# Key pages of a paged cache loaded by quadrant of partitions

### Which function is being tuned?

```python
def reference(...):
    ...
    q, k, v, xl, gl = _split_proj(xs, w_in[l])
    k_past = cache_k[l, page_table].reshape(Bd, past, N_HEADS, 2, QK_DIM)
    v_past = cache_v[l, page_table].reshape(Bd, past, N_HEADS, V_DIM)
    o = _head_rmsnorm(_attn_sample(q, k, v, k_past, v_past, lam), subln_g[l], lam_init)
    ...
    xs = _layer_norm(DEEPNORM_ALPHA * xs + _merge(o, y_lru, w_out[l]), ln1_g[l], ln1_b[l])
    ...
    f = _hier_moe(tok, ...)          # 32 experts, top 2 inside a top-1 group
```

### What does the change do?

Each page is loaded by four transfers of 64 KB, one for each quadrant of 32 partitions, in the order 0, 2, 1, 3. All four raise the same semaphore by 16, so VectorE waits for 256 in place of 64 for each use of a buffer.

```diff
--- before.py
+++ after.py
@@ -396,7 +396,8 @@
                     sp.wait_ge(s_sc, last_in_buffer(b) + 1)
                 for g in range(NPG):
                     page = ck[bass.ds(at[g] * PAGE, PAGE), :].rearrange("(r q) c -> q r c", q=4)
-                    sp.dma_start(kbufs[KBUF[b]][:, g, :], page).then_inc(s_kin[KBUF[b]][g // 4], 16)
+                    for r in (0, 2, 1, 3):
+                        sp.dma_start(kbufs[KBUF[b]][32 * r:32 * r + 32, g, :], page[r]).then_inc(s_kin[KBUF[b]][g // 4], 16)
 
             wo = A["w_out"][0].rearrange("(k p) n -> p k n", p=P)
 
@@ -1609,7 +1610,7 @@
             def keys_turn(b, part):
 
                 if part % 2 == 0:
-                    dve.wait_ge(s_kin[KBUF[b]][part // 2], 64 * uses(b))
+                    dve.wait_ge(s_kin[KBUF[b]][part // 2], 256 * uses(b))
                 for g in range(2 * part, 2 * part + 2):
                     page = kbufs[KBUF[b]][:, g, :]
                     last = v.transpose(page, page)
```

### What did one profiled run look like?

The page is one execution under the profiler, slowest core; times in us unless marked ns, Lnnn a source line. Parts: engine busy times, 40 slices in busy tenths (PEclk is TensorE's granted clock), DMA queues, the critical chain, the costliest instruction groups (busy, mean ns, idle before and its releaser), DMA issues.

```text
span 781.3 us, 10448 instructions
## 1 busy us (share of the span) xinstructions
PE 598.8 (77%) x3908; PEld 375.4 (48%) x3908; DVE 281.8 (36%) x627; ACT 138.1 (18%) x308; POOL 109.2 (14%) x170
## 2 busy tenths in 40 slices
PE   6999999979965222464399978899989867687764
PEld 5777674556643111232154554565656544353321
DVE  1561394175567131132335656411111100111156
ACT  2001721253321300000010000111111111111122
POOL 5000000201163022020101010221212112010000
PEclk9999999999988665677789987999999999999987
DMA  9330203252164657352515989599999999999773
GB/s 256 134 109 2 106 0 135 71 202 102 59 207 156 221 193 204 144 177 105 189 40 211 409 324 388 203 399 417 415 415 417 416 416 419 415 417 417 281 264 121
DMA packets 53693, 186.94 MB, mean 239 GB/s; under 512 B 9251, under 2 KB 13347, under 8 KB 42898
## 3 DMA queue, kind: packets, MB, share of 16 engines
q1 hardware_dynamic: 42816, 151.96, 50.8%
q0 software_dynamic: 8512, 29.01, 10.7%
q10 hardware_dynamic: 2322, 5.41, 1.7%
HBM read 176.84 MB, written 18.42 MB: 250 GB/s over the span
## 4 chain that ended last, share of the span: by engine, by line
PE 43%; SPq 37%; DMA 8%; issue 5%; DVE 4%; ACT 2%; POOL 0%; POOLq 0%; ACTq 0%; DVEq 0%
SPq L399 17%; PE ps L790 11%; SPq L433 6%; SPq L430 6%; PE ps L1128 5%; PE ps L987 5%; PE ps L839 4%; SPq L429 4%; PE ps L804 4%; PE ps L1151 3%; DMA arena<-in_w_down_e_dram 3%; SPq L386 2%; DMA arena<-in_cache_k_dram 2%; DMA arena<-y_rows 1%; PE ps L1048 1%
## 5 line engine op out<-in xcount | busy, mean ns | idle before, releaser
L1128 PE MATMUL ps<-arena 128*64 128x256 f32 x1088 | 122.5, 380 | 18.2 <-DMA arena<-in_w_up_e_dram 17.4
L1128 PEld LDWEIGHTS ps<-arena 128*64 128x64 f32 x1088 | 87.9, 137 | 57.6 <-DMA arena<-in_w_up_e_dram 18.4
L790 PE MATMUL ps<-arena 128*128 128x288 f32 x352 | 85.9, 407 | 0.1
L1858 DVE TENSOR_TENSOR arena<-ps,arena 128x128 f32<-128x128 f32 x34 | 9.9, 291 | 204.2 <-ACT arena L1382 204.2
L1151 PE MATMUL ps<-arena 128*64 128x512 f32 x272 | 62.1, 597 | 23.2 <-DMA arena<-in_w_down_e_dram 11.1
L1615 DVE STREAM_TRANSPOSE arena<-arena 128x512 f32<-128x512 f32 x64 | 40.3, 681 | 104.3 <-DMA arena<-in_cache_k_dram 104.1
L790 PEld LDWEIGHTS ps<-arena 128*128 128x128 f32 x352 | 66.7, 190 | 18.8 <-issue 0.5
L987 PE MATMUL ps<-arena 128*128 128x512 f32 x128 | 58.3, 601 | 0.0
L935 PE MATMUL ps<-arena 128*128 128x8 f32 x16 | 4.0, 325 | 66.9 <-DVE arena L1657 66.9
L1151 PEld LDWEIGHTS ps<-arena 128*64 128x64 f32 x272 | 21.5, 136 | 53.0 <-issue 53.0
L690 POOL DMA_INDIRECT y_rows<-arena x17 | 17.2, 1014 | 171.4 <-ACT arena L1389 170.5
(11 more groups left out here) (342 smaller groups left out, 760.2 us busy)
## 6 DMA issues: line engine op xcount, KB each, us to landing
arena<-in_w_gate_e_dram SPq DMA_DIRECT2D x34, 1024.0 KB, 15.7
arena<-in_w_up_e_dram SPq DMA_DIRECT2D x34, 1024.0 KB, 23.4
arena<-in_w_down_e_dram SPq DMA_DIRECT2D x34, 1024.0 KB, 24.7
arena<-in_cache_k_dram SPq DMA_DIRECT2D x64, 256.0 KB
arena<-in_w_in_dram SPq DMA_DIRECT2D x4, 2048.0 KB, 8.6
arena<-in_w_out_dram SPq DMA_DIRECT2D x2, 2048.0 KB, 25.5
x_rows<-arena ACTq DMA_DIRECT2D x8, 512.0 KB, 11.6
arena<-y_rows SPq DMA_DIRECT2D x4, 1024.0 KB, 8.6
```

What stands on the lines that cost most here:

```text
L790: last = mm(ps[:, b + h, 0:HALF], win[n % 2][:, k, m * P:(m + 1) * P], xT[:, k, h * HALF:(h + 1) * HALF], start=k == 0, stop=k == KD - 1)
L1128: last = mm(ps[fh * 64:fh * 64 + 64, u, 0:256], xTm[:, k, u * CAP:(u + 1) * CAP], gu[:, :, k, fh * P:(fh + 1) * P], start=k == 0, stop=k = ...
```

### What were the times without the change?

| | |
|---|---|
| device time, median of 3 | 785.84 us |
| profiled execution, its own time | 783.12 us |
| its span | 781.3 us |
| busy in the span: PE, DVE, ACT, POOL | 598.8, 281.8, 138.1, 109.2 us |
| share of the chain that ended last: PE, SyncE's issues, DMA | 43%, 37%, 8% |
| of that, the key issues (L399) | 17% |
| wait of VectorE (L1615) for keys | 104.1 us in 11 waits |
| start of the first turn of a key page, of the last | 225.4 us, 399.7 us |
| 225 to 398 us: PE, DVE busy; granted clock; DMA | 77.11, 58.74 us; 0.70; share 0.51, 171 GB/s |
| 489 to 740 us: PE busy; granted clock; DMA | 208.39 us; 1.00; share 0.97, 390 GB/s |
| two key issues that follow one another | start at 242.20 (2.31 us long) and 244.70 us |

### What did the forecast say?

SyncE's issuing was to bound the keys: from 211.3 us, six groups of 20 us, five times 5.1, 2 and 3 us give 362 us, 36 us less; 785.8 minus 36 is 750 us, range 732 to 771 us.

### Faster or slower?

The edit saved 6.8% of the run time.

The changed kernel takes 731.68 us in the median of four runs (729.32 to 731.78) against 784.55 us for the kernel before, a ratio of 0.932 (95% interval 0.9288 to 0.9352): 52.9 us less. The profiled execution took 731.63 us, its span is 729.9 us against 781.3 us, 51.4 us less.

A forecast was written before the change was run, and what follows sets the result against it.

The forecast's parts named there:

- That the backlog would go: At SyncE's key issues: a quadrant's 32 rows spread over sixteen engines, so backlog and most of the landing time go.
- That issuing would set the pace of the keys: At SyncE's key loads: 256 transfers for 64 add issuing; the last key comes at 362 us instead of 397.6 us.
- The size of an issue: At SyncE's key issues: 0.62 us for each transfer with register work, 20 us a group of 32.
- That what follows shifts with the last key: Behind the last sample: the expert weights start earlier with the last key, 36 us less.
- That VectorE can follow, and that the buffers come free in time: In the stretch of key loads: VectorE, idle for 104.1 of 173 us, keeps pace, and buffers come free in time.
- The way to a slower kernel: At SyncE's key issues: each quadrant costs 0.95 us, a group 30 us against 28, about 798 us; slower had chance 0.05.

### Why was the prediction right in its mechanism and wrong in a size?

**The main cause.** Before the change, each key page was one transfer whose source was viewed as 4 quadrants of 32 rows, and only four of the sixteen DMA engines carried it: where keys load alone the kernel before ran at 101 to 107 GB/s with two tenths of the engines busy, and the backlog held SyncE 2.3 us at an issue in the median. With that one number set to 16 in the kernel before, still one transfer of 256 KB a page, the kernel took 701.29 us instead of 785.1 us; with 2 it took 935.56 us at 51 GB/s. The small packets of SyncE's queue count the engines: with 16 groups each of the 64 transfers has 12 more than before, with 2 groups 2 fewer, and 256 quadrants have 3840 more, as 16, 2 and 16 engines instead of 4 would give. A quadrant by itself has 32 rows as its outer dimension, so the change lifts the bound: 731.68 us.

That outer dimension is what the Trainium skill names, in "DMA: Bandwidth & Descriptors", section "Why a DMA increments its semaphore by 16 and not by 1": the number of engines is the largest one up to 16 that divides the size of the slowest dimension on both sides. The runs agree: 51 GB/s at 2 and 101 to 107 GB/s at 4, an eighth and a quarter of the 417 GB/s of the experts' weights, and the small packets count 2, 4 and 16.

**Where the time went.** The last four key pages are ready 55.2 us earlier. An undisturbed page was issued every 2.50 us before, and its four quadrants take 2.0 us now, which is at most 24 us for 48 pages (an estimate from these two spacings). The issues for the last six samples' keys took 142.7 us before and 105.1 us after, 37.6 us less, so a good part of it is something else: eight issues of 5.7 to 11.6 us are gone (the longest key issue is 2.36 us now). The two longest fell where the DMA moved 272 and 260 GB/s (273.0 to 284.0 and 307.0 to 318.7 us), so other data beside the keys; with 16 groups no key issue of these six samples took over 1.35 us. The two issues of the output weights took 5.9 us less, and from the end of the last issue to its pages it was 2.4 us instead of 11.7 us, 9.3 us less. The remaining 2.4 us are an earlier start and shorter gaps between the samples.

**That the backlog would go** (predicted): right. The median issue fell from 2286 to 316 ns, and the last four pages are there 2.7 us behind the start of the last issue (339.8 and 342.49 us), where it was 14.0 us before.

**That issuing would set the pace of the keys** (in the prediction's sum): right. With eight transfers of 32 KB a page in place of four of 64 KB the kernel took 847.5 us, issues still 316 ns each; with a single whole page at a time, in plain row order, 692.88 us with no wait for keys left. The changed kernel gains 53 us where the plain transfer gains 91 us.

**The size of an issue** (the step that failed; the mechanism held): the prediction took 0.62 us for each transfer with its register work, 20 us for a sample's 32, and put the last key at 362 us and the time at 750 us, in a range from 732 us. Measured: 0.32 us for the instruction and 0.50 us from one to the next where nothing holds it; 17.06 us for the 32 transfers of the fifth sample's keys, 0.53 us each. For the 192 transfers of the last six samples, 0.09 us less for each is 17 us of the 19.5 us by which the last key pages came earlier than forecast (342.5 us); the two issues of the output weights, 0.43 and 0.50 us instead of 1 us each, and 2.4 us of landing in place of 3, both forecast without a row behind them, give nearly another 2 us. The trace of the kernel before held the better figure: an issue of the experts' weights took 327 to 362 ns, and with the 0.19 us of register work between two issues that is 0.52 to 0.55 us. Rounding this up to 0.62 us had no row behind it, and the range was closed at 732 us although 0.50 us gave 728 us in the same text. The measured 731.68 us lies just outside. That it lies so near the edge is in part luck, as 4.9 us of the earlier keys were lost again behind them.

**That what follows shifts with the last key** (predicted): nearly. The last pages were ready 55.2 us earlier, the first issue of experts' weights came 50.3 us earlier. In between, matmuls of the output projection now stand in the way: eight of them run on TensorE from 345.87 us for 3.88 us, and around them VectorE waits for TensorE 2.21 us before 346.01 us (the value products) and 2.33 us before 349.90 us (the sums). At the same two places before, at 398.88 and 400.33 us, it waited for neither. That this is most of the 4.9 us is argued from the traces, not tried. From the experts' weights on the kernel is 1.1 us shorter.

**That VectorE can follow, and that the buffers come free in time** (predicted): right. VectorE still waits 38.3 us for keys, so it isn't what sets the pace, and the issues of the last three samples' keys follow each other with nothing between but the reading of page numbers: 96 issues take 61.11 us.

**The way to a slower kernel**, that each quadrant would cost 0.95 us and the kernel take 798 us, didn't come: it was 0.53 us. Its price was also misjudged. It set 30 us for a sample's keys against "today's 28", but 28.07 us was the longest of the six; they took 142.7 us together, 23.8 us each. The prediction's own sum with 0.95 us puts the last key at 424 us and the time at 812 us.

**The order 0, 2, 1, 3** wasn't in the sum. With the order 0, 1, 2, 3 alone changed the kernel took 733.54 us, and the two intervals overlap. The Trainium skill, in "SBUF — State Buffer", section "Door 1: The DMA port swizzle", says that partitions 0 to 63 reach no more ports than 0 to 31 do, the other half reaching the others. By this the alternating order would spread two transfers in a row over both halves; landing was 3.3 us against 3.7 us in the median, which goes the same way, but a time that depends on it isn't shown, as issuing binds first.

### What carries over to other kernels?

Look at the DMA share beside the GB/s wherever a queue is held up: a rate that stays flat while a fixed part of the engines is busy means that the transfer doesn't reach the others, and the outer dimension of its view is the first thing to read. The share alone isn't enough: with eight transfers of 32 KB a page the engines were two tenths busy at 62 to 67 GB/s over many slices too, but there the issues weren't held (316 ns), and it was issuing that set the rate. Lifting the outer dimension inside one transfer was worth more than cutting the transfer up (701.29 against 731.68 us), since each piece costs its issue (about 0.5 us here, at 32 KB as at 64 KB) on a single queue. The two faster kernels, with 16 groups and with whole pages in plain order, leave the positions of a page in an order that the rest of the kernel doesn't follow; their times show what bounds the keys, and the rest would have to follow that order before either could be used. And when a sum rests on a count of 192, take its unit from the trace and carry the spread found there into the range.

### What did the runs show of the hardware?

- A transfer's number of engines followed the outer dimension of its source view and not its size: 2, 4 and 16 engines for 256 KB as 2, 4 and 16 groups, 4 for 64 KB as four groups of eight, 16 for 64 KB as 32 rows, by the small packets counted on SyncE's queue (42688, 42816, 43584, 43584 and 46656 packets in all).
- The length of an issue didn't follow the bytes: 315 to 316 ns for 32 and for 64 KB, 333 ns for 256 KB in 128 plain rows. It followed the shape: 540 ns for the same 256 KB viewed as 16 groups of eight rows, at an outer dimension of 2 or 4 no less than 541 and 537 ns, and 648 ns for 64 KB as four groups of eight. Why is open; only the shapes were varied, and no run isolates it.
- The backlog of one stream holds up whatever is issued behind it on the queue: the two issues of the output weights, themselves unchanged, took 13.24 and 11.11 us behind keys at an outer dimension of 2, 4.31 and 2.50 us at 4, and 0.39 and 0.38 us at 16.
- The granted clock over the stretch of the samples was 0.70 before (225 to 398 us) and 0.75 after (225 to 344 us), with VectorE's wait for keys down from 104.1 to 38.3 us. The changed kernel also had a stretch at 0.87 among the experts (586 to 626 us). No cost of it is seen: the DMA engines moved 417 GB/s there at a full share, and from the first issue of the experts' weights to the end it was 361.3 us against 362.4 us.
